# Decay logits as one fp32r product over 96 stacked rows, banks freed behind the clipping

**Trace summary.** One profiled execution on the slowest core, in us unless ns is written; L12 is line 12 of the kernel. 1 busy time (PEld: TensorE's weight loads), 2 busy tenths in 40 slices (PEclk: granted clock), 3 DMA queues, 4 the chain that ended last, 5 costly groups with the idle time before them and its releaser, 6 DMA issues.

```text
span 1689.1 us, 23554 instructions
## 1 busy us (share of the span) xinstructions
PE 1642.7 (97%) x8784; PEld 1466.3 (87%) x8784; DVE 1114.3 (66%) x1793; ACT 700.6 (41%) x1086; POOL 109.6 (6%) x94
## 2 busy tenths in 40 slices
PE   8999999999999999999999999999989999999997
PEld 7998777899999999999999987877768788888885
DVE  6778766487888568866785655176765664564466
ACT  4222565336333233322334555255544543343345
POOL 0200000123000000000002400000002100000002
PEclk9999999999999999999999999999999999999999
DMA  9334100031434333333322112100113233233322
GB/s 367 137 131 160 53 1 1 26 138 38 149 101 149 137 112 116 132 138 116 133 62 91 39 50 75 49 26 26 38 62 100 75 99 100 90 97 100 100 87 75
DMA packets 37282, 159.54 MB, mean 94 GB/s; under 512 B 4145, under 2 KB 4401, under 8 KB 31057
## 3 DMA queue, kind: packets, MB, share of 16 engines
q1 hardware_dynamic: 37202, 158.44, 28.4%
HBM read 156.33 MB, written 2.10 MB: 94 GB/s over the span
## 4 chain that ended last, share of the span: by engine, by line
PE 89%; DVE 4%; ACT 3%; issue 2%; DMA 1%; POOL 1%; SPq 0%; ACTq 0%; DVEq 0%; POOLq 0%
PE pm L544 55%; PE pm L526 5%; PE pm L786 4%; PE pm L874 3%; PE pm L968 3%; PE pm L715 3%; PE pm L564 2%; PE pm L741 2%; PE pm L694 2%; PE pm L921 2%; PE pm L728 1%; PE pm L904 1%; DMA ada_w<-first_ada 1%; POOL x_lo L2088 1%; PE pm L839 1%
## 5 line engine op out<-in xcount | busy, mean ns | idle before, releaser
L1483 DVE TENSOR_TENSOR w_lo<-raw,w_hi 128x1024 fp32r<-128x1024 f32 x185 | 231.0, 1250 | 332.7 <-ACT w_hi L1029 287.9
L1029 ACT ACTIVATE w_hi<-raw 128x1024 fp32r<-128x1024 f32 x171 | 181.2, 1060 | 551.5 <-PE pm L544 462.4
L544 PE MATMUL pm<-x_hi,w_hi 128*128 128x384 f32 (+1 forms) x1272 | 373.7, 351 | 0.0
L544 PE MATMUL pm<-x_lo,w_hi 128*128 128x384 f32 (+1 forms) x1272 | 372.8, 351 | 0.0
L544 PE MATMUL pm<-x_hi,w_lo 128*128 128x384 f32 (+1 forms) x1272 | 372.7, 351 | 0.0
L544 PEld LDWEIGHTS pm<-x_hi,w_hi 128*128 128x128 f32 x1272 | 232.4, 188 | 15.6 <-DVE w_lo L1483 1.0
L544 PEld LDWEIGHTS pm<-x_lo,w_hi 128*128 128x128 f32 x1272 | 233.1, 188 | 14.4
L544 PEld LDWEIGHTS pm<-x_hi,w_lo 128*128 128x128 f32 x1272 | 233.0, 188 | 14.3
L2106 POOL TENSOR_TENSOR sum<-sum,sq_t 128x768 f32<-128x768 f32 (+1 forms) x28 | 46.9, 1673 | 941.3 <-ACT sq_t L1170 941.3
L1509 DVE CUSTOM_DVE_ANT_0 ada_w<-ada_w,cond_rep 128x1024 f32<-128x1024 f32 x80 | 102.5, 1282 | 0.0
L544 PE MATMUL pm<-hid_hi,w_hi 128*128 128x384 f32 (+1 forms) x330 | 98.8, 353 | 0.3 <-DVE w_lo L1483 0.3
(11 more groups left out here) (258 smaller groups left out, 2786.9 us busy)
## 6 DMA issues: line engine op xcount, KB each, us to landing
raw<-slabs SPq DMA_DIRECT2D x185, 512.0 KB, 3.7
ada_w<-ada SPq DMA_DIRECT2D x44, 1024.0 KB, 4.9
ada_w<-first_ada SPq DMA_DIRECT2D x4, 1024.0 KB, 18.1
raw<-gates SPq DMA_DIRECT2D x8, 512.0 KB, 3.6
h_res<-x SPq DMA_DIRECT2D x4, 768.0 KB, 16.1
out<-h_res SPq DMA_DIRECT2D x8, 256.0 KB, 2.0
rope<-rope SPq DMA_DIRECT2D x1, 512.0 KB, 22.9
level_f<-level SPq DMA_DIRECT2D x1, 448.0 KB, 4.4
```

The source lines that it names most:

```text
L544: last = pe.matmul(out_p[:, at:at + b - a], w[slot][:, ks], x[:, k, a:b], start=(k == 0 and w is w_hi and x is hi), stop=(k == tiles - 1 a ...
L1029: act.activation(w_hi[nxt % 2][:, :], raw[nxt % 4][:, :], ACT.Copy).then_inc(sem["split_hi"], 1)
L1483: dve.tensor_tensor(w_lo[nxt % 2][:, :], raw[nxt % 4][:, :], w_hi[nxt % 2][:, :].bitcast(FP32), ALU.subtract).then_inc(sem["split_lo"], 1)
```

**Starting point.**

- time, median of 3 runs: 1694.54 us (1692.79 to 1694.88)
- the profiled execution, its time: 1690.97 us
- its span: 1689.1 us
- TensorE busy: 1642.7 us, 97%
- VectorE busy: 1114.3 us, 66%
- ScalarE busy: 700.6 us, 41%
- mean granted TensorE clock: 0.992
- share of TensorE in the chain that ended last: 89%

**Computes.**

```python
low = jnp.einsum('btd,zdr->zbtr', h, w_a1)                            # 16 columns for each z
logits = jnp.einsum('zbtr,zrk->zbtk', low, w_a2) + b_a[:, None, None, :]
log_decay = jax.nn.log_sigmoid(logits.astype(jnp.float32)) / GLA_GATE_NORM
...
cum = jnp.cumsum(lc, axis=2)
```

**Patch.** The low-rank slab repeats its 32 columns three times, so that `low` arrives on 96 rows. `low_parts` holds in them the fp32r rounding of `low`, its remainder, and the rounding again. `a2_parts` holds the rounded second factor twice and then its remainder. One fp32r product over 96 rows then gives hi x hi + hi x lo + lo x hi. ScalarE rounds both, VectorE takes both remainders; the new function `lower_low` does so for `low`, and runs ahead of that step's weight remainder. Besides, the next logits, and the value slabs that take over the logits' banks, wait for the clipping of the logits and no longer for the finished decays. `LOW_ROWS` is 32.

```diff
         [junk_f], _ = scratch(free_at + 7 * 4 * TOK, ("junk_f", [KT * P]))
 
         [gla_v, cum], _ = scratch(hid_at, ("gla_v", [TOK // P, 8 * P]), ("cum", [2, GLA_HEADS, TOK]))
-        [a2, restart], _ = scratch(ada_at, ("a2", [2, GLA_HEADS * P]), ("restart", [TOK]))
+        [a2, restart], at = scratch(ada_at, ("a2", [2, GLA_HEADS * P]), ("restart", [TOK]))
+        [a2_parts], _ = scratch(at, ("a2_parts", [2, GLA_HEADS * P]), dtype=FP32R)
         [gla_g], _ = scratch(ada_at, ("gla_g", [KT, LAT]))
         [gla_k, gla_q], gla_at = scratch(free_at, ("gla_k", [GLA_HEADS, TOK]), ("gla_q", [GLA_HEADS, LAT]))
         [soft], _ = scratch(gla_at, ("soft", [2, TOK]))
-        [clipped, low], _ = scratch(cond_rep_at, ("clipped", [TOK]), ("low", [TOK]))
+        [clipped], at = scratch(cond_rep_at, ("clipped", [TOK]))
+        [low_parts], _ = scratch(at, ("low_parts", [TOK]), dtype=FP32R)
         [k_out], k_out_end = scratch(cond_rep_at, ("k_out", [TOK]))
         level = nc.alloc_sbuf_tensor_at("level", [P, GLA_LEVELS, P], mybir.dt.uint8, offset=k_out_end)
         [q_in], q_in_end = scratch(k_out_end + GLA_LEVELS * P, ("q_in", [2, LAT]))
...
                 z, h = j // GLA_HEADS, j % GLA_HEADS
                 if j == 0:
                     pe.wait_ge(sem["low_done"], 1)
-                    pe.wait_ge(sem["a2_in"], 16)
+                    pe.wait_ge(sem["a2_done"], 1)
 
                     pe.wait_ge(sem["centred"], 2 * KT)
                 if j >= 2:
-                    pe.wait_ge(sem["ld_done"], j - 1)
+                    pe.wait_ge(sem["clipped"], j - 1)
                 for a, b in HALVES:
-                    last = pe.matmul(pm[2 + j % 2][:, a:b], a2[0:2 * GLA_RANK, z, h * P:(h + 1) * P],
-                                     low[0:2 * GLA_RANK, a:b], start=True, stop=True)
+                    last = pe.matmul(pm[2 + j % 2][:, a:b], a2_parts[0:3 * LOW_ROWS, z, h * P:(h + 1) * P],
+                                     low_parts[0:3 * LOW_ROWS, a:b], start=True, stop=True)
                 last.then_inc(sem["logit_done"], 1)
 
             first_modulated(S_GLA, 1, TOK)
...
                     if (g, j, t) == (0, 0, 3):
                         pe.wait_ge(sem["psum_free"], S_GLA_V)
                     if (g, j, t) == (0, 0, 4):
-                        pe.wait_ge(sem["ld_done"], 2 * GLA_HEADS - 1)
+                        pe.wait_ge(sem["clipped"], 2 * GLA_HEADS - 1)
                     if (g, j, t) == (1, 0, 0):
-                        pe.wait_ge(sem["ld_done"], 2 * GLA_HEADS)
+                        pe.wait_ge(sem["clipped"], 2 * GLA_HEADS)
                     if (g, j) == (1, 0) and t >= 2:
                         pe.wait_ge(sem["v_copied"], TOK // P + (1, 4, 2, 3)[t - 2])
                     for kk in range(2):
...
             norm_phase(1, TOK)
 
             def take_low(s, i, u, src):
-                act.activation(tile_for(low[0:2 * GLA_RANK, :]), bank_of(src[0:2 * GLA_RANK, :]), ACT.Copy).then_inc(sem["psum_free"], 1)
-                act.wait_ge(sem["psum_free"], s + 1)
-                act.sem_inc(sem["low_done"], 1)
+                act.activation(tile_for(low_parts[0:3 * LOW_ROWS, :]), bank_of(src[0:3 * LOW_ROWS, :]), ACT.Copy).then_inc(
+                    sem["low_rounded"], 1)
+                act.wait_ge(sem["low_done"], 1)
+                act.sem_inc(sem["psum_free"], 1)
+
+            act.wait_ge(sem["a2_in"], 16)
+            act.activation(a2_parts[0:3 * LOW_ROWS, :, :], a2[0:3 * LOW_ROWS, :, :], ACT.Copy).then_inc(sem["a2_rounded"], 1)
 
             def take_key(s, i, u, src):
                 act.activation(tile_for(gla_k[:, u - 1, :]), bank_of(src), ACT.Copy).then_inc(sem["psum_free"], 1)
...
                 dve.wait_ge(sem["abs_done"], j + 1)
                 if j >= 1:
                     dve.wait_ge(sem["ld_done"], j)
-                order.mark(dve.tensor_scalar(clipped[:, :], pm[2 + j % 2][:, 0:TOK], col("b_a", j), 0.0, ALU.add, ALU.min))
-                order.wait()
+                dve.tensor_scalar(clipped[:, :], pm[2 + j % 2][:, 0:TOK], col("b_a", j), 0.0, ALU.add, ALU.min).then_inc(
+                    sem["clipped"], 1)
+                dve.wait_ge(sem["clipped"], j + 1)
                 dve.wait_ge(sem["log_done"], j + 1)
                 order.mark(dve.tensor_tensor(clipped[:, :], clipped[:, :], soft[:, j % 2, :], ALU.subtract))
                 order.wait()
...
                     last = dve.tensor_tensor(cum[:, 1 - z, h, :], cum[:, 1 - z, h, :], clipped[:, :], ALU.subtract)
                 last.then_inc(sem["ld_done"], 1)
 
-            step(S_GLA, 0, 0)
+            dve.wait_ge(sem["a2_rounded"], 1)
+            hi_lo = slice(2 * LOW_ROWS, 3 * LOW_ROWS)
+            dve.tensor_tensor(a2_parts[hi_lo, :, :], a2[hi_lo, :, :], a2_parts[hi_lo, :, :].bitcast(FP32), ALU.subtract).then_inc(
+                sem["a2_done"], 1)
+
+            def lower_low(s, i, u, src):
+
+                rows = slice(LOW_ROWS, 2 * LOW_ROWS)
+                dve.wait_ge(sem["low_rounded"], 1)
+                dve.tensor_tensor(tile_for(low_parts[rows, :]), bank_of(src[rows, :]), tile_for(low_parts[rows, :]).bitcast(FP32),
+                                  ALU.subtract).then_inc(sem["low_done"], 1)
+
+            step(S_GLA, 0, 0, lower_low, first=True)
             for n in range(2 * GLA_HEADS):
                 step(S_GLA, 0, n + 1)
                 if n % 2 == 0:
...
 
     value_cols = np.concatenate([attn_w_in[0][:, n * P:(n + 1) * P] for n in ATTN_COLS[12:]], axis=1)
     got = [cut(attn_w_in[0], n) for n in ATTN_COLS[:12]] + values(value_cols) + [cut(attn_w_out[0], n) for n in range(KT)] + ffn(0)
-    rank = np.concatenate([gla_w_a1[0, 0], gla_w_a1[0, 1]], axis=1)
+    rank = np.concatenate([gla_w_a1[0, 0], gla_w_a1[0, 1]] * 3, axis=1)
     got += [cut(rank, 0)] + [cut(gla_w_in[0], n) for n in (*range(4, 8), *range(0, 4))]
     got += values(gla_w_in[0][:, 8 * P:12 * P]) + values(gla_w_in[0][:, 12 * P:16 * P])
     got += [cut(gla_w_out[0], n) for n in range(KT)] + ffn(1)
...
     a2 = np.zeros((2 * GLA_RANK, 2, GLA_HEADS * P), np.float32)
     for z in range(2):
         a2[z * GLA_RANK:(z + 1) * GLA_RANK, z] = gla_w_a2[0, z]
+    a2 = np.concatenate([a2] * 3)
 
 
     slabs, gates = _slabs(attn_w_in, attn_w_out, gla_w_in, gla_w_a1, gla_w_out, ffn_w_up, ffn_w_down)
```

More of the change, by code:

```diff
@@ L28 @@
 GLA_RANK = 16
+LOW_ROWS = 2 * GLA_RANK
 GLA_CHUNK = 128
@@ L224, in trunk @@
                  "stat_done", "h_ready", "mod_f", "mod_c", "x_hi_done", "centred", "std_done", "lin_done", "silu_done",
-                 "acc_free", "hid_split", "a2_in", "level_in", "level_done", "low_done", "logit_done",
+                 "acc_free", "hid_split", "a2_in", "level_in", "level_done", "low_done", "low_rounded", "a2_rounded", "a2_done", "clipped", "logit_done",
                  "abs_done", "log_done", "ld_done", "step_raw", "step_exp", "folded", "k_grown", "q_grown", "k_merged", "keys_set", "q_set", "q_kept", "gram_done",
@@ L473, in _ @@
             sp.wait_ge(sem["ada_taken"], ADA_TILES)
-            sp.dma_start(a2[0:2 * GLA_RANK, :, :], a2_in).then_inc(sem["a2_in"], 16)
+            sp.dma_start(a2[0:3 * LOW_ROWS, :, :], a2_in).then_inc(sem["a2_in"], 16)
             with sp.Fori(23, S_GLA_OUT // 4) as i:
```

**Estimate beforehand.** TensorE, busy 97% of the span, was taken to bound the kernel. Of 10 us of TensorE work and waits removed over the logit pairs, about 6 reach the end: 1694.5 - 6 = 1688.5 us, range 1685.0 to 1692.0 us.

**Outcome.** New time over old: 0.9958, so close to no change.

The changed kernel takes 1684.68 us, the median of 5 runs (1683.47 to 1686.92); the kernel before, run beside it, takes 1692.79 us (1690.93 to 1694.88). The ratio is 0.9958 with a 95% interval of 0.9945 to 0.9972, so the change takes 4.7 to 9.3 us off, 7.1 us at the middle.

The account below looks back on a forecast made before the run.

Parts of the forecast that it names:

- two passes: The eight logits: float32 products that TensorE issues in two passes, a later pair taking 2.79 us, against about 0.7 us predicted.
- First pair: Logits behind the low-rank rows: wait grows from 1.5 to about 2.6 us, products fall from 4.0 to 0.7-1.4 us; 2.1 us gained.
- Second and third pair: Logits: 2.1 us less TensorE work each, 4.2 us in all; TensorE about 2 us early before slab 6, so 2.5 us remain.
- Fourth pair: Last logits: product done early, TensorE waits 4 to 5 us ahead of slab 8, chain to the value products 1.6 us shorter.
- TensorE ran at half clock behind this pair; I expect that to stay: Behind the first pair of logits: half clock expected to stay, with no gain from it counted.
- the 6 us of the sum: Whole kernel: of 10 us of TensorE work and waits removed, about 6 reach the end.
- The way to the other side: Waits ahead of first pair and slab 8 each prolong half clock some 7 us, giving back 3.5 us twice; near 1696 us.

**Why the prediction was right, and where its sum was off.**

**What causes the gain.** TensorE bounds this kernel, and the products of the logits now hold it for a quarter of the time: a pair took 2.77 us in float32 over 32 rows and takes 0.70 us in fp32r over 96 rows. Over all four pairs that is 9.4 us less, of which 7.1 us reach the end by the ratio of the times. With that new product issued four times over, so that a pair is as long as before, the kernel took 1690.39 us beside 1691.01 us before (ratio 0.9990, interval 0.9980 to 1.0001): the gain of 7.1 us (ratio 0.9958) is gone but for 1.7 us that cannot be told from zero. With the new product alone and the banks released as before it was 5.2 us faster (0.9969), and with the early release alone 1.4 us with an interval that holds zero (0.9992, 0.9982 to 1.0003). The product is the main cause and the release the smaller part, at most 3.0 us by its interval: up to the second value slab it gave 0.6 us, and 1.7 us more if the shorter last head of the scan, seen in all four profiles with the release and in neither without it, comes of it, which is not shown. The clock is not the main cause either, for among runs at the same mean granted clock of 0.993 the change still gave 4.7 us (1690.49 us in 7 runs before, 1685.79 us in 3 after).

The Trainium skill ("FP8 and Floating Point Precision", TensorE Precision Notes) says that true FP32 takes four passes through the array. The trace agrees: one logit of 768 tokens went from 1.4 us to 0.35 us, a factor of 4.0. (The profile counts only two records for each float32 product, which is where the prediction's "two passes" came from; its sum went by the measured 2.79 us and not by that count.) Nor do more rows cost anything: the Trainium skill ("TensorE: Matmul & The Clock Gate", Why this matters for your kernels) says that a product over 32 rows takes as long as one over 128, and here 768 columns over 96 rows take 0.35 us, as two products of 384 columns over 128 rows do.

(Slab 0 gives the low-rank rows, slabs 1 to 8 keys and queries; the pairs of logits stand behind slabs 1, 3, 5 and 7, the value slabs behind slab 8.)

**First pair: right, but for the clock behind it.** The prediction had 2.1 us gained, a longer wait for the low-rank remainder (2.6 us) against shorter products. Measured: a wait of 2.48 us where it was 1.53 us, 1.05 us of products (partly at half clock) where it was 3.95 us, and slab 2 starts 1.95 us sooner.

**Second and third pair: right.** It had 2.1 us less product each, and TensorE about 2 us too early for the remainder ahead of slab 6, so that 2.5 us of 4.2 us remain. Measured: 2.07 us less each, and a wait of 1.55 us that was not there before; from slab 2 to slab 6 the lead grew by 3.5 us, 0.8 us of them by the clock in slab 2, so 2.7 us remain. The reason it gave fits the timelines: ScalarE takes its split and its copy before the softplus, and VectorE makes the next weights' remainders only behind the decays.

**Fourth pair: right.** It had a wait of 4 to 5 us ahead of slab 8, measured 4.46 us, and a chain 1.6 us shorter, since the last logits no longer wait for finished decays and then stand in it. Measured: from the start of slab 6 to that of the second value slab it is 31.5 us where it was 33.2 us, 1.65 us less, and ScalarE's last Abs (the first step of its softplus, which reads the logits) starts 0.10 us behind the decays that release it (1027.31 to 1027.41 us), where before it came 1.6 us behind them, after the product. Whether the wait ahead of slab 8 is a real price and not idle time off the path was tried: with VectorE's remainders of slab 8 and of the second value slab moved between the decays, the wait went and the kernel took 1682.98 us, 2.0 us better than the changed kernel by the ratios. The intervals of the two overlap, so this points to a price and does not prove one.

**The step that was mis-sized: "TensorE ran at half clock behind this pair; I expect that to stay".** The slow stretch stayed but was shorter: slab 2 took 9.65 us at a mean granted clock of 0.85 instead of 10.44 us at 0.79, 0.8 us that the sum did not have. With it, the 6 us of the sum come close to the 7.1 us by which the second value slab starts sooner. The shorter slow stretch went with the new product in all six profiles: over the first pair and slab 2 (17 us) the mean granted clock was 0.80 in both kernels with the float32 product and 0.90 in all four with the new one, also where it was issued four times over. What about the new product does it, its kind, its rows or the longer wait ahead of it, is not shown.

**The level.** The prediction subtracted 6 us from 1694.5 us and named 1688.5 us, with 1685.0 us as its lower bound. The changed kernel took 1684.68 us, 3.8 us below the number and 0.3 us below the bound. Only 1.1 us of the difference lie in the gain (7.1 us by the ratio, which would give 1687.4 us from 1694.5); most of the rest is that the three runs it started from were high, for the kernel before took 1692.79 us in the 5 runs beside the change, and 1691.01 us in 29 later ones. The clock is behind much of that spread: the kernel before had a median of 1693.3 us in the seven of those 29 runs with a mean granted clock of 0.991, and of 1689.4 us in the three with 0.995.

**The way to the other side.** It was that the longer waits hold TensorE at half clock for 3.5 us more, twice. They did not: the stretch behind the first wait was shorter, as told above, and behind the wait of 4.46 us slab 8 took 6.9 us at 0.79, where before it took 7.1 us at 0.76 without such a wait. But the danger is not empty. With the new product issued four times over, slab 8 came behind a wait of 2.60 us and took 8.3 us at 0.65, 1.2 us longer than before.

**What to carry to other kernels.**

Where TensorE bounds a kernel, look for small float32 products: here a pair took 2.77 us, and stacking the high and low parts as rows of one fp32r product brought it to 0.70 us. That needs three times the rows, here 96 of 128. Then follow the engines that feed TensorE, since what is saved in one place is given back where it overtakes them: here the logits' products shrank by about 9 us and TensorE's waits grew by 5 us, most of it waiting for VectorE. And before adding up microseconds, see how far the kernel's own runs lie apart: three runs put its level 3.5 us above that of 29. Where each run comes with its mean granted clock, compare runs of a like clock too.

**What the runs showed of the hardware.**

The stretches at half clock (granted clock 0.50, the 1.2 GHz level, in the window 977.2 to 981.5 us before) do not stay in one place for the same instructions. The kernel before had one behind the third pair (0.87 over 12.7 us) and none behind the second; with the early bank release alone, which changes nothing there, it stood behind the second pair and the third had 1.00 (window in us, its length, busy us of TensorE, its weight loads, VectorE, ScalarE and GpSimd, granted clock, DMA share, GB/s):

```profile
1001.80:1017.40 15.60, 15.60 (x73) 14.31 (x72) 8.93 (x9) 8.39 (x9) 0.00 (x0) 0.89 0.12 34
1020.20:1031.30 11.10, 11.10 (x49) 8.93 (x48) 5.49 (x6) 8.07 (x9) 0.00 (x0) 1.00 0.16 49
```

Each such stretch is worth about 1.6 us (15.6 against 14.0 us for the same slabs at 1.00). In the last head of the scan, the time from the last product of queries and keys to the next key products was 4.37 us in the profiled execution of the kernel before and 4.36 us in that of the new product alone, but 2.69 us in the one with the early release alone, whose code there is that of before, and in the changed kernel. The two other profiles of kernels with the early release have 2.68 and 2.69 us as well, so it may go with the release and not be chance; six profiles do not settle that. Either way a difference of 1.5 to 2 us between two profiles can be the clock's alone, and the runs must tell it from the change. The Trainium skill ("TensorE: Matmul & The Clock Gate", Part 1: The HAM clock gate) describes a gate with two levels, 1.2 and 2.4 GHz; the granted clock of 0.50 and of 1.00 in these windows agrees.

What TensorE did before such a stretch: the one behind the third pair of the kernel before followed 2.8 us of float32 products over 32 rows, with no wait. Fp32r products over 96 rows that held TensorE as long, the new product issued four times over, were not followed by one there or behind the second pair (1.00 over the 10.9 us behind the third pair).

A pause of 1.55 us with the array busy on both sides (ahead of slab 6) left the clock at 1.00. The stretch behind the first pair was slow both after 1.53 us of waiting and 4.03 us of float32 products over 32 rows, and after 2.48 us of waiting and 1.25 us of fp32r products over 96.
